# Turning the global group's keys with VectorE and GpSimd instead of TensorE in a two-layer attention trunk

## The chip, the cores and the metric

One core of one Trainium2 chip runs the whole program. The metric is device time in microseconds (us) of one execution; less is better. Engines: TensorE (PE; its weight loads are PEld), VectorE (DVE), ScalarE (ACT), GpSimd (POOL) and SyncE (SP), which issues the DMAs.

## What is computed

Two layers over 256 tokens of width 1024, float32. A layer projects the normed input to queries, keys and values of two head groups, rotates queries and keys, does attention in each group, norms both outputs, projects them back, and adds; then a SwiGLU feed-forward part of width 2816 follows in the same way.

```
proj = rms_norm(x, g_attn_pre) @ w_in + b_in
mq, mk, mv, sq, sk, sv = split(proj)          # q and k get rotary positions
mo = rms_norm(moba_attention(mq, mk, mv), g_moba_out)       # 8 heads of 64
so = rms_norm(swa_sink_attention(sq, sk, sv, sinks), g_swa_out)  # 8 q heads, 2 kv heads
x = x + rms_norm(concat([mo, so]) @ w_out, g_attn_post)
h = rms_norm(x, g_ffn_pre)
x = x + rms_norm((silu(h @ w_gate) * (h @ w_up)) @ w_down, g_ffn_post)
```

With 256 tokens and blocks of 256 keys there is no earlier block to select, so the global group ("MoBA") is plain causal attention over 256 keys. The local group ("SWA") has a window of 128 and a sink per head.

## The kernel before, in words

**Tokens** lie on the partitions in two tiles, t = 0 and 1, of 128. **Weights** stream from HBM in 46 blocks per layer of 1 MB (blocks 0 to 8 the input projection, 9 to 12 the output projection, then gate, up and down). Each block goes into one of three `raw` places (`load_block` on SP, L345, which waits until the block three before it was split), is rounded to `w_h` by ACT (`hi`, L532) and gets its remainder `w_l = raw - w_h` from DVE (`lo`, L790); there are four places of `w_h`/`w_l`. PE then makes three products per pair of tiles, high by high, high by low and low by high (`multiply`, L1146). `after(L, b)` on ACT and DVE stands for the splitting of the block that takes the place of block b, which is b + 4: `after(L, 3)` is block 7.

**The order of work** is written out by hand, one program per engine, in order; the engines meet at semaphores only. Projections are named by ci: 0 the local keys and values, 1 the local queries, 2 the global keys, 3 the global queries, 4 the global values. `project` (L839, DVE) adds the bias and calls `rotate` (L860, DVE), whose four operations (L877, L878, L881, L883) read and write SBUF. The result `roped[ci, t]`, tokens on partitions, must be turned to features on partitions: `qk` on PE makes four transposes against the identity into bank 6 (`transpose`, L1212, operation at L1216) and `keep_qk` on ACT (L597) copies the bank to `kT` or `qT`.

**Attention** goes in three rounds per group (t = 0; t = 1 with the first two pairs of heads; t = 1 with the other two). A round is `scores` (PE, L1228), `maxima` (DVE, L886, operations at L902), `exps` (ACT, L606), `probs_transposed` (PE), `keep_probsT` (ACT, L621), `values` (PE, L1250), and after the last round of a tile `normalise` (DVE, L913), `sum_o` (ACT, L638), `rms_o` (POOL, L486, two operations at L489 and L490), `scale_o` (DVE, L928) and `mix` (PE). In this text the first, second and third local rounds are (SWA, 0), (SWA, 1), (SWA, 2), and the global ones (MOBA, 0) to (MOBA, 2); PE has the products of blocks 5 to 12 between them.

**POOL** is otherwise idle in the attention part. In the feed-forward part it has the second half of a turn that the change reuses: DVE transposes 32x32 squares (`squares_f`, L976, operation at L983), and POOL copies each square to its partition block in 16 copies of 32 partitions (`exchange`, L494, operation at L502).

The buffer `gain_b` holds one row of 1024 gains on every partition: `g_attn_post` from the start of a layer (used first in `scale_y`, L936, after the output projection) and `g_ffn_post` from block 24 on. The order on DVE around the change, before, is this:

```
if L == 0: ... normalise(L, SWA, 0); maxima(L, SWA, 1); project(L, 2, 0)
else:      ... project(L, 2, 0); after(L, 2); normalise(L, SWA, 0); maxima(L, SWA, 1)
project(L, 2, 1)
if L: after(L, 3)
project(L, 3, 0)
maxima(L, SWA, 2)
if L == 0: after(L, 3)
scale_o(L, SWA, 0)
after(L, 4)
project(L, 3, 1)
after(L, 5)
maxima(L, MOBA, 0)
```

L == 0 is called layer one here, L == 1 layer two.

Of the kernel before, what the change touches and what calls it, by code (L numbers as in the profile page):

```python
# [25 lines left out]
P = 128  # L26
D = 1024
T = 2
# [117 lines left out]
for j in range(2):  # L146
    HOLDS[4 + j].append(("ht", 0, j, 1))
    for g in (SWA, MOBA):
        for r in range(3):
            HOLDS[4 + j] += [("scores", g, r, j), ("pt", g, r, j)]  # L150
    HOLDS[4 + j].append(("ht", 1, j, 1))
HOLDS[6] += [("ht", 0, 0, 0), ("qk", 0, 0), ("qk", 1, 0), ("qk", 0, 1), ("qk", 1, 1), ("qk", 2, 0), ("qk", 2, 1),
             ("qk", 3, 0), ("qk", 3, 1), ("mix", SWA, 0), ("mix", SWA, 1), ("mix", MOBA, 0), ("mix", MOBA, 1),
# [5 lines left out]
def trunk(nc, x_in, b_in, g_attn_pre, g_attn_post, g_moba, g_swa, sinks_in,  # L159
# [3 lines left out]
    with ExitStack() as ctx:  # L163
# [3 lines left out]
        def sem(name):  # L167
            return ctx.enter_context(nc.semaphore(name))
# [28 lines left out]
        squares = [work[:, 2 + t, :] for t in range(T)]  # L197
        crossed = [work[:, 4 + t, :] for t in range(T)]
# [66 lines left out]
        squares_ready = [sem(f"squares_ready{t}") for t in range(T)]  # L265
        crossed_in = [sem(f"crossed_in{t}") for t in range(T)]
# [72 lines left out]
        def _(sp):  # L339
# [46 lines left out]
            for L in range(depth):  # L386
                for b in range(RAW + 1, NB):
                    load_block(L, b)
                    if b == 6:
                        place_free(rows_ready, ROWS.done(L, (0, 1)))  # L390
                        sp.dma_start(gain_a[:, 0:GROUP], broadcast(g_moba[L], GROUP)).then_inc(gain_a_in, 16)
                        sp.dma_start(gain_a[:, GROUP:D], broadcast(g_swa[L], GROUP)).then_inc(gain_a_in, 16)

                        sp.dma_start(gain_b[:], broadcast(g_attn_post[L], D)).then_inc(gain_b_in, 16)
                    if b == 7:
                        projected(L, 0, 1)
                        load_bias(L, 2)
                    if b == 9:
                        projected(L, 1, 1)
                        load_bias(L, 3)  # L400
                    if b == 11:
                        projected(L, 2, 1)
                        load_bias(L, 4)
                    if b == 15:
                        projected(L, 4, 1)
                        sp.dma_start(gain_ffn, broadcast(g_ffn_pre[L], D)).then_inc(gain_ffn_in, 16)
                    if b == 24:
                        place_free(x_ready, X_READY.done(L, (0, 1)))
                        sp.dma_start(gain_b[:], broadcast(g_ffn_post[L], D)).then_inc(gain_b_in, 16)
# [21 lines left out]
        def _(pool):  # L431
# [73 lines left out]

            pool.wait_ge(const_ready, 8)
            rms_x(0, 0, 0)
            rms_x(0, 0, 1)
            for L in range(depth):
                rms_o(L, SWA, 0)  # L510
                rms_o(L, SWA, 1)
# [19 lines left out]
        def _(act):  # L531
# [65 lines left out]
            def keep_qk(L, ci, t):  # L597
# [3 lines left out]
                dst = (kT[SWA], qT[SWA], kT[MOBA], qT[MOBA])[ci]  # L601
# [70 lines left out]
            for L in range(depth):  # L672
# [27 lines left out]
                keep_qk(L, 2, 0)  # L700
                exps(L, SWA, 2)
                sink_exps(L, 1)
                keep_qk(L, 2, 1)
# [76 lines left out]
        def _(dve):  # L780
# [79 lines left out]
            def rotate(L, ci, t, n):  # L860
# [6 lines left out]
                if (ci, t) in ((2, 1), (3, 0), (3, 1)):  # L867
                    past = {(2, 1): (1, 0), (3, 0): (1, 1), (3, 1): (2, 0)}[ci, t]
                    held = BANK_OF[("qk", *past)]
                    dve.wait_ge(full[held], HELD[held].done(L, ("qk", *past)))  # L870
# [5 lines left out]
                                     for m in (stage, rope_tmp))  # L876
# [7 lines left out]
                                        ALU.add).then_inc(rotated, 1)  # L884

# [120 lines left out]
            for L in range(depth):  # L1006
                if L == 0:
# [11 lines left out]
                    project(L, 2, 0)  # L1019
                else:  # L1020
# [10 lines left out]
                    project(L, 2, 0)  # L1031
                    after(L, 2)
# [3 lines left out]
                if L:  # L1036
                    after(L, 3)
                project(L, 3, 0)
                maxima(L, SWA, 2)
# [93 lines left out]
        def _(pe):  # L1133
# [94 lines left out]
            def scores(L, g, r):  # L1228
# [4 lines left out]
                for name in (last_q, last_k):  # L1233
                    landed(L, name)
# [74 lines left out]
            for L in range(depth):  # L1309
# [40 lines left out]
                qk(L, 2, 0)  # L1350
# [4 lines left out]
                qk(L, 2, 1)  # L1355
# [114 lines left out]
```

## Time and profile before

| what | value |
|---|---|
| median of three runs | 577.75 us (577.18 to 577.88) |
| the profiled execution | 577.79 us |
| its span | 575.92 us |
| granted TensorE clock over the span | 1.0 of full speed |
| layer one's attention stage | about 21 to 100 us |
| layer two's attention stage | about 300 to 380 us |

The span is the time between the first and the last instruction of the profiled execution; its own time also has what lies around it. Times in the profile count from the start of the span. Durations of PE's matmuls overlap, as they are pipelined, so the distance between two starts tells more than a duration. A busy operation's line is that of a helper where one is called: L793 is the remainder of a weight block, L1216 any transpose on PE, L902 any row maximum.

### The profile page before, as it was taken

To read this page: it belongs to the slowest core of one execution; us is meant where nothing else is said; L and a number is where in the kernel's file an instruction comes from. 1 tells how busy PE (TensorE), PEld (TensorE's weight loads), DVE (VectorE), ACT (ScalarE), POOL (GpSimd) and SP (SyncE) were. 2 spreads that over 40 slices of the span, in tenths; PEclk is the share of its full clock that TensorE was granted. 3 is DMA by queue.
4 is the path that set the end of the run, shared out by engine and by line. 5 is a ranking of instruction groups with operands and counts; after the bars stand their busy time and mean duration, and the time that the engine had idled before them with its cause. 6 is when DMAs were issued, how large, how long until landed. Compare 5 with 4: busy or idle time off the path is not lost.

```text
span 575.9 us, 8312 instructions
## 1 busy us (share of the span) xinstructions
PE 567.1 (98%) x3108; PEld 467.3 (81%) x3108; DVE 374.5 (65%) x485; ACT 293.3 (51%) x419; POOL 231.1 (40%) x452
## 2 busy tenths in 40 slices
PE   8999999999999999999999999999999999999996
PEld 5878877888888889888888888778888888898884
DVE  5889875946746747265597987576746646545632
ACT  6575765755354453154556655674554354425420
POOL 1200001516797797810120000043297797799000
PEclk9999999999999999999999999999999999999999
DMA  8953633528555560579266443516575455252701
GB/s 295 384 186 155 237 147 110 215 95 314 220 216 177 191 209 20 210 261 322 80 239 200 171 164 122 208 39 255 212 263 182 183 212 181 119 220 80 286 1 73
DMA packets 18584, 107.31 MB, mean 186 GB/s; under 512 B 2800, under 2 KB 3056, under 8 KB 7024
## 3 DMA queue, kind: packets, MB, share of 16 engines
q1 hardware_dynamic: 18544, 106.78, 50.6%
q8 instruction: 25, 0.41, 0.3%
q14 instruction: 15, 0.12, 0.1%
HBM read 105.72 MB, written 1.05 MB: 185 GB/s over the span
## 4 chain that ended last, share of the span: by engine, by line
PE 91%; DVE 5%; ACT 1%; DMA 1%; issue 1%; DVEq 0%; SPq 0%; POOLq 0%; POOL 0%; ACTq 0%
PE bank L1176 82%; PE bank L1216 4%; PE bank L1268 2%; PE bank L1241 2%; PE bank L1201 2%; DMA raw<-in_w_blocks 1%; DVE w_l L793 1%; DVE bank L902 1%; DVE work L855 1%; DVE work L877 0%; DVE work L943 0%; DVE work L878 0%; ACT work L593 0%; DVE work L922 0%; ACT actT_h L558 0%
## 5 line engine op out<-in xcount | busy, mean ns | idle before, releaser
L793 DVE TENSOR_TENSOR w_l<-raw,w_h 128x2048 fp32r<-128x2048 f32 x90 | 206.4, 2302 | 115.1 <-ACT w_h L544 115.0
L1176 PE MATMUL bank<-w_h,actT_h 128*128 128x512 f32 (+1 forms) x600 | 230.3, 384 | 0.1
L544 ACT ACTIVATE w_h<-raw 128x2048 fp32r<-128x2048 f32 x90 | 171.8, 1914 | 111.3 <-PE bank L1176 87.9
L1176 PE MATMUL bank<-w_h,actT_l 128*128 128x512 f32 (+1 forms) x600 | 225.6, 376 | 0.0
L1176 PE MATMUL bank<-w_l,actT_h 128*128 128x512 f32 (+1 forms) x600 | 225.2, 375 | 0.0
L502 POOL COPY work<-work 32x128 f32<-32x128 f32 (+1 forms) x384 | 189.4, 493 | 75.4 <-DVE work L983 59.6
L1176 PEld LDWEIGHTS bank<-w_h,actT_h 128*128 128x128 f32 x600 | 113.1, 188 | 22.8 <-DVE actT_l L823 1.8
L1176 PEld LDWEIGHTS bank<-w_h,actT_l 128*128 128x128 f32 x600 | 113.0, 188 | 21.0
L1176 PEld LDWEIGHTS bank<-w_l,actT_h 128*128 128x128 f32 x600 | 113.2, 189 | 18.7
L489 POOL TENSOR_TENSOR norms<-norms,constants 128x1 f32<-128x1 f32 x8 | 1.5, 192 | 147.7 <-ACT bank L641 147.7
L1176 PE MATMUL bank<-w_h,fT_h 128*128 128x512 f32 x160 | 49.4, 390 | 0.0
L1176 PE MATMUL bank<-w_l,fT_h 128*128 128x512 f32 x160 | 49.3, 389 | 0.0
L1176 PE MATMUL bank<-w_h,fT_l 128*128 128x512 f32 x160 | 49.3, 389 | 0.0
L615 ACT ACTIVATE work<-bank,neg_max 128x128 f32<-128x128 f32 (+1 forms) x64 | 25.9, 425 | 24.6 <-DVE neg_max L902 24.5
L479 POOL TENSOR_TENSOR norms<-norms,constants 128x1 f32<-128x1 f32 x8 | 6.7, 837 | 71.4 <-ACT work L593 71.4
L1176 PEld LDWEIGHTS bank<-w_l,fT_h 128*128 128x128 f32 x160 | 30.0, 188 | 6.3
L1176 PEld LDWEIGHTS bank<-w_h,fT_l 128*128 128x128 f32 x160 | 30.0, 188 | 6.2
L1176 PEld LDWEIGHTS bank<-w_h,fT_h 128*128 128x128 f32 x160 | 29.8, 188 | 6.0
L1216 PE MATMUL bank<-ident,work 128*128 128x128 f32 x228 | 32.5, 274 | 0.7 <-ACT work L615 0.5
L1216 PEld LDWEIGHTS bank<-ident,work 128*128 128x128 f32 x228 | 26.6, 140 | 7.8 <-ACT work L615 1.9
L579 ACT ACTIVATE fT_h<-work 128x512 fp32r<-128x512 f32 x20 | 12.5, 624 | 40.1 <-POOL work L502 40.1
L653 ACT ACTIVATE work<-bank,norms 128x512 f32<-128x512 f32 (+1 forms) x24 | 15.4, 650 | 22.2 <-PE bank L1176 22.2
(77 smaller groups left out, 401.7 us busy)
## 6 DMA issues: line engine op xcount, KB each, us to landing
raw<-in_w_blocks SPq DMA_DIRECT2D x90, 1024.0 KB, 4.9
bias<-in_b_in SPq DMA_DIRECT2D x8, 256.0 KB, 6.0
raw<-in_w_blocks SPq DMA_DIRECT2D x3, 512.0 KB, 8.8
x<-in_x SPq DMA_DIRECT2D x2, 512.0 KB, 9.1
gain_b<-in_g_attn_post SPq DMA_DIRECT2D x2, 512.0 KB, 7.7
bias<-in_g_ffn_pre SPq DMA_DIRECT2D x2, 512.0 KB, 5.6
gain_b<-in_g_ffn_post SPq DMA_DIRECT2D x2, 512.0 KB, 5.8
work<-in_x_first_transposed SPq DMA_DIRECT2D x1, 516.0 KB, 3.4
```

Source lines behind the costliest of these rows:

```text
L479: link(L, nc.gpsimd.tensor_tensor(ss_y[:, t, 0:1], ss_y[:, t, 0:1], eps, ALU.add))
L502: ins = nc.gpsimd.tensor_copy(crossed[t][32 * j:32 * j + 32, i * n:(i + 1) * n], squares[t][32 * i:32 * i + 32, j * n:(j + 1) * n])
L544: nc.scalar.activation(w["h"][:, slot(b), :], raw[:, r, :], ACT.Copy).then_inc(hi_ready, 1)
L579: nc.scalar.activation(f_part("h", c, t), f_view(c, t), ACT.Copy).then_inc(f_hi_ready, 1)
L615: last = nc.scalar.activation(probs[:, j, n * keys:(n + 1) * keys], bank[4 + j][:, n * keys:(n + 1) * keys], ACT.Exp, bias=neg_max[:, g, t ...
L653: nc.scalar.activation(silu[t][:, 0:n], bank[b][:, 0:n], ACT.Silu, scale=rstd_x[:, t:t + 1]).then_inc(drained[b], 1)
L793: nc.vector.tensor_tensor(w["l"][:, slot(b), :], raw[:, slot(b, RAW), :], w["h"][:, slot(b), :].bitcast(F32), ALU.subtract).then_inc(lo_re ...
L1176: ins = nc.tensor.matmul(bank[BANK_OF[name]][:, 0:n], left[s][:, at + k, tokens(t)], right[r][:, k, c * BANK:c * BANK + n], start=first an ...
L1201: ins = nc.tensor.matmul(bank[BANK_OF[name]][:, 0:n], actT[s][:, k, tokens(t)], right[r][:, k, :], start=first, stop=last and (s, r) == pr ...
L1216: ins = nc.tensor.transpose(out_[:, q * P:(q + 1) * P], src(q), ident[:])
L1241: ins = nc.tensor.matmul(bank[4 + j][:, n * keys:(n + 1) * keys], qT[g][side, i, tokens(t)], kT[g][side, i if g == MOBA else 0, 0:keys], s ...
L1268: ins = nc.tensor.matmul(bank[b][rows, h * HEAD:(h + 1) * HEAD], probsT[:, j, at + side * HEAD:at + (side + 1) * HEAD], v[g][:, kb, cols], ...
```

## The change

The global keys, projection 2, no longer go through PE and ACT. For each tile t:

- DVE gets `square_k`, right after the rotation (or, for t = 1, later): one 128x512 transpose of 32x32 squares from `roped[2, t]` into `k_squares[t]`, which is one half of `gain_b`.
- POOL gets `cross_k`: 16 copies of 32 partitions by four rows of 32 elements, from `k_squares[t]` to `kT[MOBA]`. `cross_k(L, 0)` stands ahead of `rms_o(L, SWA, 0)`, `cross_k(L, 1)` ahead of `rms_o(L, SWA, 1)`. After each, POOL waits for its own last copy.
- PE's `qk(L, 2, t)` and ACT's `keep_qk(L, 2, t)` are taken out; the global scores wait for `k_crossed`.
- The rotation of (3, 1) waits for the first transpose on DVE, where it waited for `qk(2, 0)`.
- The load of `g_attn_post` into `gain_b` moves on SP from behind block 6 to behind block 11 and the fourth bias, and waits there for both crossings of the layer.
- In layer one `maxima(L, SWA, 2)` moves ahead of `project(L, 3, 0)`; `square_k(L, 1)` follows it. In layer two it stays where it was, with `square_k(L, 1)` behind it.

```diff
@@ -149,8 +149,7 @@
...
     HOLDS[4 + j].append(("ht", 1, j, 1))
-HOLDS[6] += [("ht", 0, 0, 0), ("qk", 0, 0), ("qk", 1, 0), ("qk", 0, 1), ("qk", 1, 1), ("qk", 2, 0), ("qk", 2, 1),
-             ("qk", 3, 0), ("qk", 3, 1), ("mix", SWA, 0), ("mix", SWA, 1), ("mix", MOBA, 0), ("mix", MOBA, 1),
+HOLDS[6] += [("ht", 0, 0, 0), ("qk", 0, 0), ("qk", 1, 0), ("qk", 0, 1), ("qk", 1, 1), ("qk", 3, 0), ("qk", 3, 1), ("mix", SWA, 0), ("mix", SWA, 1), ("mix", MOBA, 0), ("mix", MOBA, 1),
              ("ht", 1, 0, 0)]
@@ -195,6 +194,7 @@
...
         squares = [work[:, 2 + t, :] for t in range(T)]
+        k_squares = [gain_b[:, t * GROUP:(t + 1) * GROUP] for t in range(T)]
         crossed = [work[:, 4 + t, :] for t in range(T)]
@@ -263,6 +263,8 @@
...
         squares_ready = [sem(f"squares_ready{t}") for t in range(T)]
+        k_squares_ready = sem("k_squares_ready")
+        k_crossed = sem("k_crossed")
         crossed_in = [sem(f"crossed_in{t}") for t in range(T)]
@@ -390,8 +392,6 @@
...
                         sp.dma_start(gain_a[:, GROUP:D], broadcast(g_swa[L], GROUP)).then_inc(gain_a_in, 16)
-
-                        sp.dma_start(gain_b[:], broadcast(g_attn_post[L], D)).then_inc(gain_b_in, 16)
                     if b == 7:
@@ -401,6 +401,8 @@
...
                         load_bias(L, 4)
+                        place_free(k_crossed, T * (L + 1))
+                        sp.dma_start(gain_b[:], broadcast(g_attn_post[L], D)).then_inc(gain_b_in, 16)
                     if b == 15:
@@ -503,11 +505,29 @@
...
+            def cross_k(L, t):
+
+                pool.wait_ge(k_squares_ready, T * L + t + 1)
+                if t == 0:
+                    pool.wait_ge(rstd_x_ready, R_X.done(L, (0, 1)))
+                else:
+                    pool.wait_ge(rstd_o_ready, R_O.done(L, (SWA, 0)))
+                square = k_squares[t].rearrange("p (i c b) -> p i c b", i=4, b=32)
+                for a in range(4):
+                    for c in range(4):
+                        at = t * P + 32 * a
+                        ins = nc.gpsimd.tensor_copy(kT[MOBA][32 * c:32 * c + 32, :, at:at + 32],
+                                                    square[32 * a:32 * a + 32, :, c, :])
+                ins.then_inc(k_crossed, 1)
+                pool.wait_ge(k_crossed, T * L + t + 1)
+
             pool.wait_ge(const_ready, 8)
...
             for L in range(depth):
+                cross_k(L, 0)
                 rms_o(L, SWA, 0)
+                cross_k(L, 1)
                 rms_o(L, SWA, 1)
@@ -598,7 +618,7 @@
...
                 act.wait_ge(full[b], HELD[b].done(L, ("qk", ci, t)))
-                dst = (kT[SWA], qT[SWA], kT[MOBA], qT[MOBA])[ci]
+                dst = {0: kT[SWA], 1: qT[SWA], 3: qT[MOBA]}[ci]
                 n = dst.shape[1]
@@ -697,10 +717,8 @@
...
                 keep_probsT(L, SWA, 1)
-                keep_qk(L, 2, 0)
                 exps(L, SWA, 2)
                 sink_exps(L, 1)
-                keep_qk(L, 2, 1)
                 keep_probsT(L, SWA, 2)
@@ -866,8 +884,11 @@
...
                     past = {(2, 1): (1, 0), (3, 0): (1, 1), (3, 1): (2, 0)}[ci, t]
-                    held = BANK_OF[("qk", *past)]
-                    dve.wait_ge(full[held], HELD[held].done(L, ("qk", *past)))
+                    if past == (2, 0):
+                        dve.wait_ge(k_squares_ready, T * L + 1)
+                    else:
+                        held = BANK_OF[("qk", *past)]
+                        dve.wait_ge(full[held], HELD[held].done(L, ("qk", *past)))
                 dve.wait_ge(drained[b], HELD[b].done(L, ("proj", ci, t)) + 1)
@@ -882,6 +903,11 @@
...
                                         ALU.add).then_inc(rotated, 1)
+
+            def square_k(L, t):
+
+                dve.wait_ge(rotated, turned(L, (2, t)))
+                nc.vector.transpose(k_squares[t], roped[2, t]).then_inc(k_squares_ready, 1)
@@ -1017,6 +1043,7 @@
...
                     project(L, 2, 0)
+                    square_k(L, 0)
                 else:
@@ -1029,14 +1056,20 @@
...
                     project(L, 2, 0)
+                    square_k(L, 0)
                     after(L, 2)
...
                 project(L, 2, 1)
-                if L:
+                if L == 0:
+                    maxima(L, SWA, 2)
+                    square_k(L, 1)
+                    project(L, 3, 0)
+                else:
                     after(L, 3)
-                project(L, 3, 0)
-                maxima(L, SWA, 2)
+                    project(L, 3, 0)
+                    maxima(L, SWA, 2)
+                    square_k(L, 1)
                 if L == 0:
@@ -1230,8 +1263,11 @@
...
                 last_q, last_k = (("qk", 1, t), ("qk", 0, t)) if g == SWA else (("qk", 3, t), ("qk", 2, t))
-                for name in (last_q, last_k):
-                    landed(L, name)
+                landed(L, last_q)
+                if g == SWA:
+                    landed(L, last_k)
+                else:
+                    pe.wait_ge(k_crossed, T * L + t + 1)
                 for j in range(2):
@@ -1347,12 +1383,10 @@
...
                 probs_transposed(L, SWA, 1, 1)
-                qk(L, 2, 0)
                 values(L, SWA, 1, 0)
...
                 multiply(L, 1, 5)
-                qk(L, 2, 1)
                 multiply(L, 1, 6, (0,))
```

## Rows read from the trace of the kernel before

**Rows 1.** The page: busy time (us, share, instructions), and the chain by engine.
```profile
PE 567.1 (98%) x3108; PEld 467.3 (81%) x3108; DVE 374.5 (65%) x485; ACT 293.3 (51%) x419; POOL 231.1 (40%) x452
PE 91%; DVE 5%; ACT 1%; DMA 1%; issue 1%; DVEq 0%; SPq 0%; POOLq 0%; POOL 0%; ACTq 0%
```
**Rows 2.** The chain in order of time, layer one: start us, us, what.
```profile
57.07 0.67 ACT work L615 x3
...
62.63 0.44 PE bank L1216 x4
```
**Rows 3.** Timeline of PE, layer one: start us, us, engine, line, operation, [idle before].
```profile
57.04 0.60 PE L1216 MATMUL bank<-ident,work 128*128 128x128 f32 x4
57.87 0.63 PE L1216 MATMUL bank<-ident,work 128*128 128x128 f32 x4 [0.23 <-ACT work L615]
...
59.72 0.40 PE L1176 MATMUL bank<-w_h,actT_h 128*128 128x512 f32 x1
```
**Rows 4.** Busy time by window: us, then PE, PEld, DVE, ACT, POOL, clock, DMA.
```profile
49.00:58.00 9.00, 8.75 (x77) 6.91 (x76) 8.56 (x20) 4.27 (x16) 1.07 (x2) 1.00 0.01 2
```
**Rows 5.** Timeline of DVE in the feed-forward part: the transpose and its successor.
```profile
132.81 0.70 DVE L983 STREAM_TRANSPOSE work<-work 128x512 f32<-128x512 f32 x1
133.44 0.70 DVE L973 SCALAR_TENSOR_TENSOR work<-bank,norms,work 128x512 f32<-128x512 f32 x1
```
**Rows 6.** Timeline of DVE, layer one, 51 to 59 us.
```profile
51.96 0.75 DVE L855 SCALAR_TENSOR_TENSOR work<-bank,norms,bias 128x512 f32<-128x512 f32 x1
...
54.81 0.49 DVE L902 CUSTOM_DVE_ANT_0 bank<-bank,masks,neg_sinks 128x256 f32<-128x256 f32 x1
...
56.69 2.29 DVE L793 TENSOR_TENSOR w_l<-raw,w_h 128x2048 fp32r<-128x2048 f32 x1
58.89 0.75 DVE L932 SCALAR_TENSOR_TENSOR work<-work,norms,gain_a 128x512 f32<-128x512 f32 x1
```
**Rows 7.** Timeline of DVE, ACT and PE, layer one, 66 to 81 us.
```profile
66.82 0.29 DVE L902 CUSTOM_DVE_ANT_0 bank<-bank,masks 128x128 f32<-128x128 f32 x1
...
67.95 0.37 ACT L615 ACTIVATE work<-bank,neg_max 128x128 f32<-128x128 f32 x1
...
72.39 0.75 DVE L932 SCALAR_TENSOR_TENSOR work<-work,norms,gain_a 128x512 f32<-128x512 f32 x1 [1.83 <-POOL norms L490]
...
80.62 0.20 ACT L615 ACTIVATION_READ_ACCUMULATOR work<-bank,neg_max 128x1 f32 x1
...
80.96 0.63 PE L1216 MATMUL bank<-ident,work 128*128 128x128 f32 x4
```
**Rows 8.** Timeline of POOL's copies: alone (128 and 64 wide), beside subtractions.
```profile
141.15 3.27 POOL L502 COPY work<-work 32x128 f32<-32x128 f32 x10
...
239.07 3.51 POOL L502 COPY work<-work 32x64 f32<-32x64 f32 x13
...
528.97 4.45 POOL L502 COPY work<-work 32x64 f32<-32x64 f32 x2
```
**Rows 9.** Timeline of DVE: three subtractions in a row, copies beside, and none.
```profile
528.74 6.83 DVE L793 TENSOR_TENSOR w_l<-raw,w_h 128x2048 fp32r<-128x2048 f32 x3 [3.15 <-ACT w_h L544]
...
248.08 6.70 DVE L793 TENSOR_TENSOR w_l<-raw,w_h 128x2048 fp32r<-128x2048 f32 x3 [3.08 <-ACT w_h L544]
```
**Rows 10.** Timeline of DVE, ACT and PE, layer two, 321 to 341 us.
```profile
321.98 2.29 DVE L793 TENSOR_TENSOR w_l<-raw,w_h 128x2048 fp32r<-128x2048 f32 x1
...
337.45 0.21 ACT L615 ACTIVATION_READ_ACCUMULATOR work<-bank,neg_max 128x1 f32 x1
...
338.29 1.04 PE L1216 MATMUL bank<-ident,work 128*128 128x128 f32 x8
...
340.75 0.75 DVE L855 SCALAR_TENSOR_TENSOR work<-bank,norms,bias 128x512 f32<-128x512 f32 x1 [1.17 <-PE bank L1176]
```
**Rows 11.** Timeline, layer one: POOL's rms_o, SP's issue and ACT's conversion of block 12.
```profile
49.95 0.88 POOL L490 TENSOR_TENSOR norms<-norms,constants 128x1 f32<-128x1 f32 x1
...
66.99 0.33 SPq L349 DMA_DIRECT2D raw<-in_w_blocks  x1
...
83.94 1.90 ACT L544 ACTIVATE w_h<-raw 128x2048 fp32r<-128x2048 f32 x1
```

## The prediction

> **What bounds the kernel now.** The page comes first: TensorE (PE) is busy 98% of the span and the chain that ended last lies on it for 91%, VectorE (DVE) for 5% [rows 1]. So an edit pays only if it shortens PE's own work, and costs as soon as it makes PE wait. The chain in order of time is read next, for where it leaves PE: in layer one it runs over the exponentials of the third local round (ACT, 57.07) into a group of transposes at 57.87, and a group of four transposes costs the chain 0.44 [rows 2]. PE's timeline shows the same place: a wait of 0.23 at 57.87, then the block-7 product at 59.72 [rows 3]. The window table for 49 to 58 us shows why: DVE is busy 8.56 of 9.00 us and PE 8.75 of 9.00; GpSimd (POOL) has 1.07 [rows 4]. In this stage there are two engines with no slack, and the change takes work off one and gives work to the other.
>
> **What is removed.** Two groups of four transposes per layer, qk(2,0) and qk(2,1): 4 x 0.44 = 1.76 us of PE in all [rows 2]. Four copies kT<-bank on ACT go too; I cost them at nothing, since ACT's exponentials here wait for DVE's maxima, not for ACT.
>
> **What DVE gets, layer one.** A 128x512 transpose starts at 132.81 and the operation behind it at 133.44: 0.63 each [rows 5]. In the order of before, DVE rotates (2,0), (2,1), (3,0) (L855 at 51.96), does the maxima of the third local round at 54.81, the subtraction of block 7 at 56.69, and scale_o at 58.89, with no idle time between [rows 6]. The move puts the maxima ahead of rotation (3,0), so the exponentials end some 2.4 us earlier and the wait of 0.23 at 57.87 goes. But the subtraction of block 7 stands behind all of it in both orders: it comes 2 x 0.63 later, less about 0.13 that the rotation no longer waits at its start (my reading of the start at 51.96; the maxima now stand between it and the rotation before): 1.13. Block 7 is then ready at 56.69 + 2.29 + 1.13 = 60.11. PE was there at 59.72; without two groups (0.88) and the wait it would be there by 58.6. What is late next is therefore block 7, and PE starts it 0.4 us later than before, not 1.1 earlier: the transposes' whole saving in this layer turns into a wait.
>
> **Where the rest of the delay lands.** After it DVE has no slack: block 8, rotation (3,1), block 9, maxima of the first global round at 66.82; ACT's exponentials start at 67.95, right behind them; their row sums lead over POOL to scale_o at 72.39; then blocks 10 and 11 and the maxima of the second global round, whose exponentials end at 80.62 + 0.20 = 80.82, and PE's transposes of them start at 80.96 [rows 7]. The idle 1.83 ahead of 72.39 is itself a wait for that chain, so it absorbs nothing. PE thus takes the full DVE delay at 80.96, and all that follows is PE's.
>
> **What POOL's copies cost DVE.** POOL's copies of 32x128 run at 3.27 / 10 = 0.33 each alone, those of 32x64 at 3.51 / 13 = 0.27; but two copies beside subtractions took 4.45, 2.2 each: one copy per subtraction [rows 8]. Three subtractions with copies beside them took 6.83, three without 6.70: 0.04 each [rows 9]. I take the same for every DVE operation that reads two SBUF tiles (the four of a rotation, a subtraction, scale_o), and nothing for those that read PSUM or transpose. From the first transpose to the second global maxima layer one has 12 in three rotations, three subtractions and one scale_o beside copies: 16 x 0.04 = 0.64. The lower end is nothing; the upper is half the hold of a copy, 16 x 0.1 = 1.6, since a copy that is just running delays its neighbour by part of its 0.33. The Trainium skill, SBUF — State Buffer, section SBUF: two separate sides, says that the read interface shared by the two engines is an exclusive lock, held for the whole instruction, when a VectorE instruction has two SBUF inputs and a GpSimd one reads SBUF. By that rule POOL's 2.2 per copy follows, and the trace agrees; a VectorE operation would wait up to a whole 0.33 behind a copy, 16 x 0.17 = 2.7 on the mean instead of 0.64, and there the row of 0.04 speaks for less.
>
> **Layer two.** Its order is not moved. DVE's block-6 subtraction (321.98) follows the new transpose of (2,0), so the maxima of the third local round come 0.63 later, plus 6 x 0.04 for two subtractions and a rotation: 0.87. Their exponentials end at 337.45 + 0.21 = 337.66, now 338.53, and PE needs some 0.14 from there (80.82 to 80.96 above): 338.7. Before, the second four of PE's eight transposes at 338.29 started at about 338.7 [rows 10]. Two groups removed bring PE there up to 0.88 earlier, and it waits it off: 0.0, with another 0.1 for the transpose's own wait for its rotation. Behind it DVE has idled 1.17 until PE at 340.75 [rows 10], which takes up the second transpose. Layer two: +0.1.
>
> **POOL's own queue.** cross_k(0) starts when the transpose ends, about 49.5 in layer one: 16 x 0.33 = 5.3, and four of them stretched by a rotation, ends at 55.7. Behind it on POOL is rms_o(SWA,0), 0.88 at 49.95 before [rows 11], now to 57; DVE wants it for scale_o at 58.89 + 1.1 + 0.4 = 60.4. Cover 3.4. cross_k(1) follows and ends near 69 (one copy per subtraction); the second global round's scores need it near 77, and rms_o(SWA,1) is wanted about 73. On SP, the new wait for both copies stands ahead of the gain_b load and of weight block 12, issued at 66.99 before: now at 70, with 512 KB ahead of it. Block 12's conversion on ACT starts at 83.94 [rows 11]; a load lands in some 5 to 8 us. Costed at nothing; cover 6. The gain_b load of before at layer start was waited for by none.
>
> **The unknown price** is the new copy: it has 128 elements per partition in four rows of 32 at a stride. Ends: 0.33, the contiguous copy; and 0.33 + 3 x 0.21 = 0.96, if each row pays again what the rows of 0.33 and 0.27 leave as a fixed part (2 x 0.27 - 0.33). I take 0.33: same elements, one instruction. The Trainium skill, GPSIMD Engine Reference, section Performance pitfalls for Q7 kernels, says that small read commands cost about 102 cycles each that do not overlap, and that one four-dimensional pattern avoids it; as an estimate from that page, a row paid singly would make a copy about 0.59.
>
> **Sum.** 1.13 + 0.64 + 0.1 = +1.9. The profiled execution took 577.79 (span 575.92), 0.04 above the median of 577.75, so both scales agree: 577.75 + 1.9 = 579.6.
>
> **Rivals.**
> - *Half hidden:* POOL's copies don't slow DVE, and PE's place at 80.96 or DVE's start had some tenths of slack. The sum is 1.13 - 0.1 in layer two, down to 0.4 in all: 578.2 to 578.8. For it: 0.04 is a small number from long operations. Chance 0.22.
> - *Faster:* DVE's added work does not reach PE, which keeps its 1.76 and the 0.23: 575.8. Decided at block 7: the two transposes would have to cost DVE under 0.1 together. Rows 4, 5 and 6 speak against. Chance 0.06.
> - *Slow copies:* the strided copy costs over 0.53. Then rms_o(SWA,0) comes after 60.4 and DVE stands at scale_o with blocks 8 and 9 behind it. At 0.6 the first wait is about 1 and that for rms_o(SWA,1) about as much: 582; at 0.96, POOL is done at 67, block 8 is ready 7 later, and the second crossing costs the like again: over 590. Chance 0.08.
> - *Full lock:* a DVE operation with two SBUF inputs waits out the whole copy that is running, 0.17 on the mean of a 0.33 pitch. 16 x 0.17 = 2.7 in place of 0.64, layer two +0.8 more (6 x 0.13): 582.2 at most, 581.7 if layer two hides it. Chance 0.08, as three subtractions beside copies grew by 0.13 only [rows 9]. This is the skill's page on SBUF taken at its word (above).
> - *Forecast:* 0.56.
>
> A difference of 0.2%, 1.2 us, is about what a measurement of this kernel can tell from none. Below 578.9 the case counts as the same. Slower: the forecast but for a tail, the full lock and the slow copies: 0.69; same 0.24; faster 0.07. The range: the low end takes in most of the half-hidden case and a bit of gain, 577.6; the upper end the price of 1.6 for the contention and the slow copies at 0.6: 582.2.
>
> **What would show it.** Right: PE has a wait of about 1.5 ahead of block 7 near 60 and one of about 1.3 at the transposes of the second global round; the wait at 57.87 is gone; POOL copies of 0.28 alone, stretched to a DVE operation's length beside it; the layer one chain leaves PE for DVE's subtraction; layer two's third local transposes wait for ACT. Wrong: copies over 0.5; a DVE idle at scale_o until POOL; PE waiting for k_crossed at the global scores; ACT waiting for block 12; or PE ahead of 59.72 at block 7.

## The result, and the profile of the changed kernel

The changed kernel takes 579.72 us (median of 7 runs, 579.23 to 581.05) against 577.75 (7 runs): the ratio is 1.0036, 95% interval 1.0027 to 1.0045, so it is slower by about 2.0 us. The forecast was 579.6. The profiled execution took 580.33 with a span of 578.4. The traces of the kernels in this text reach their first local scores between 31.8 and 34.3 us, and a second profile of the changed kernel does so 0.6 later than its first, so the start of the span is no good zero. The two attention stages are measured here from PE's own starts, from its first local scores to the start of its third global scores. The two starts in layer one, of the kernel before (first fence) and of the changed one:

```profile
32.31 0.38 PE L1241 MATMUL bank<-kT,qT 64*128 64x128 f32 x2
...
85.81 0.49 PE L1241 MATMUL bank<-kT,qT 64*128 64x256 f32 x2
```
```profile
32.63 0.38 PE L1277 MATMUL bank<-kT,qT 64*128 64x128 f32 x2
...
88.01 0.49 PE L1277 MATMUL bank<-kT,qT 64*128 64x256 f32 x2
```

That is 53.50 before and 55.38 now: layer one costs 1.9. The changed kernel's stage starts 0.32 later (32.63 against 32.31); that is taken off where the text sets one of its times against one of before.

The page, and PE's waits in the changed kernel (columns: who waited for whom, us in total, times, longest):

```profile
PE 566.2 (98%) x3092; PEld 465.9 (81%) x3092; DVE 378.6 (65%) x489; ACT 291.6 (50%) x415; POOL 262.6 (45%) x516
PE 81%; DVE 11%; DMA 3%; ACT 2%; issue 2%; SPq 0%; POOL 0%; DVEq 0%; POOLq 0%; ACTq 0%
```
```profile
PE bank L1249 <- ACT work L635: 1.5, 3, 1.0
...
PE bank L1209 <- DVE w_l L811: 1.5, 1, 1.5
```

Against [rows 1], PE has 16 matmuls fewer (3092 for 3108) and the chain lies on DVE for 11% where it was 5%. PE's timeline in layer one:

```profile
50.52 0.30 PE L1304 MATMUL bank<-v_swa,work 128*64 128x64 f32 x3 [0.44 <-issue]
...
58.92 0.39 PE L1209 MATMUL bank<-w_h,actT_l 128*128 128x512 f32 x1
60.76 0.50 PE L1209 MATMUL bank<-w_h,actT_h 128*128 128x512 f32 x1 [1.45 <-DVE w_l L811]
...
83.15 0.30 PE L1249 MATMUL bank<-ident,work 128*128 128x128 f32 x1 [0.96 <-ACT work L635]
```

The wait at 57.87 of [rows 3] is gone. In its place PE waits 1.45 ahead of block 7, and 0.96 for the exponentials of the second global round, at 83.15 where [rows 7] have 80.96. The 0.44 at 50.52 is the place from which qk(2,0) was taken. The row names no releaser; what comes next on PE, the values of the second local round, needs ACT's copies of the probabilities. Those copies and the values in the kernel before (first fence), and the copies in the changed kernel:

```profile
49.49 1.09 ACT L631 ACTIVATE work<-bank 128x512 f32<-128x512 f32 x2
...
50.20 1.15 PE L1268 MATMUL bank<-v_swa,work 128*64 128x64 f32 x32
```
```profile
49.81 1.09 ACT L651 ACTIVATE work<-bank 128x512 f32<-128x512 f32 x2
```

The values start 0.71 behind the first copy in both kernels. So qk(2,0) stood in the shadow of that copy before, and taking it out gives PE nothing in layer one. DVE's timeline shows what came in between:

```profile
49.12 0.71 DVE L910 STREAM_TRANSPOSE gain_b<-work 128x512 f32<-128x512 f32 x1
...
50.57 0.81 DVE L898 TENSOR_TENSOR work<-work,sin 128x512 f32<-128x512 f32 x1
...
54.75 0.70 DVE L910 STREAM_TRANSPOSE gain_b<-work 128x512 f32<-128x512 f32 x1
...
58.34 2.37 DVE L811 TENSOR_TENSOR w_l<-raw,w_h 128x2048 fp32r<-128x2048 f32 x1
60.63 0.77 DVE L958 SCALAR_TENSOR_TENSOR work<-work,norms,gain_a 128x512 f32<-128x512 f32 x1
...
68.95 0.29 DVE L928 CUSTOM_DVE_ANT_0 bank<-bank,masks 128x128 f32<-128x128 f32 x1
```

Beside the two transposes, block 7's subtraction takes 2.37 where it took 2.29 [rows 6], and the first global maxima start at 68.95; less the later start of the stage (0.32) that is 1.8 after the 66.82 of [rows 7]. In the window from 49 to 58 us DVE is at 8.65 of 9.00 and POOL at 7.15, where it had 1.07 [rows 4]:

```profile
49.00:58.00 9.00, 8.56 (x74) 6.92 (x73) 8.65 (x22) 4.39 (x15) 7.15 (x20) 1.00 0.01 3
```

POOL's timeline (the first crossing, three of its copies, one beside block 8's subtraction), and SP's:

```profile
49.90 6.18 POOL L519 COPY kT<-gain_b 32x128 f32<-32x128 f32 x16 [24.46 <-DVE gain_b L910]
...
49.90 0.94 POOL L519 COPY kT<-gain_b 32x128 f32<-32x128 f32 x3 [24.46 <-DVE gain_b L910]
...
61.59 2.26 POOL L519 COPY kT<-gain_b 32x128 f32<-32x128 f32 x1
```
```profile
70.27 0.33 SPq L405 DMA_DIRECT2D gain_b<-in_g_attn_post  x1
70.70 0.37 SPq L351 DMA_DIRECT2D raw<-in_w_blocks  x1
```

A copy with four strided rows costs what a contiguous one does ([rows 8]: 0.33 from start to start; the three here end 0.94 after the first starts, which fits 0.33 and a last copy of 0.29). The crossing takes 6.18, one copy beside a subtraction 2.26, and the gain's load waits until 70.27. The Trainium skill, SBUF — State Buffer, section Who interferes with whom, says that "a DVE instruction with two SBUF inputs contends with a GpSimd instruction that reads SBUF". The copy of 2.26 beside block 8's subtraction agrees.

Layer two, DVE and PE:

```profile
321.31 0.75 DVE L873 SCALAR_TENSOR_TENSOR work<-bank,norms,bias 128x512 f32<-128x512 f32 x1 [0.68 <-DMA bias<-in_b_in]
...
341.11 0.30 PE L1249 MATMUL bank<-ident,work 128*128 128x128 f32 x1 [0.29 <-ACT work L635]
```

PE now waits for the third local exponentials, as forecast, and this stage costs 0.25 (from the first local to the third global scores 55.45, before 55.20). The wait for the bias at 321.31 is taken up below.

### The profile page after: what moved, and what is told of

The parts are those of the page before. It is cut to its first block, busy times and chain, and to the rows that moved or that the text cites. A ratio compares the mean times of both kernels' runs of the same rounds, so it can differ in the third digit from the quotient of the medians.

```text
span 578.4 us, 8350 instructions
## 1 busy us (share of the span) xinstructions
PE 566.2 (98%) x3092; PEld 465.9 (81%) x3092; DVE 378.6 (65%) x489; ACT 291.6 (50%) x415; POOL 262.6 (45%) x516
## 4 chain that ended last, share of the span: by engine, by line
PE 81%; DVE 11%; DMA 3%; ACT 2%; issue 2%; SPq 0%; POOL 0%; DVEq 0%; POOLq 0%; ACTq 0%
PE bank L1209 75%; DVE w_l L811 3%; PE bank L1249 3%; PE bank L1234 2%; DVE bank L928 1%; DMA bias<-in_b_in 1%; DMA raw<-in_w_blocks 1%; PE bank L1304 1%; DVE work L898 1%; DVE work L873 1%; PE bank L1277 1%; DVE work L899 1%; ACT work L635 1%; DVE work L904 1%; DVE work L958 0%
## 5 line engine op out<-in xcount | busy, mean ns | idle before, releaser
L504 POOL COPY work<-work 32x128 f32<-32x128 f32 (+1 forms) x384 | 184.0, 479 | 75.4 <-DVE work L1009 59.6
L519 POOL COPY kT<-gain_b 32x128 f32<-32x128 f32 x64 | 35.2, 550 | 57.9 <-DVE gain_b L910 55.3
L481 POOL TENSOR_TENSOR norms<-norms,constants 128x1 f32<-128x1 f32 x8 | 6.7, 836 | 76.8 <-ACT work L613 76.8
L1249 PE MATMUL bank<-ident,work 128*128 128x128 f32 x212 | 30.5, 275 | 1.8 <-ACT work L635 1.5
L1249 PEld LDWEIGHTS bank<-ident,work 128*128 128x128 f32 x212 | 24.7, 140 | 9.0 <-ACT work L635 3.3
L491 POOL TENSOR_TENSOR norms<-norms,constants 128x1 f32<-128x1 f32 x8 | 3.4, 429 | 55.0 <-ACT bank L661 54.9
```

Of the source, the lines that this page charges most:

```text
L481: link(L, nc.gpsimd.tensor_tensor(ss_y[:, t, 0:1], ss_y[:, t, 0:1], eps, ALU.add))
L504: ins = nc.gpsimd.tensor_copy(crossed[t][32 * j:32 * j + 32, i * n:(i + 1) * n], squares[t][32 * i:32 * i + 32, j * n:(j + 1) * n])
L519: ins = nc.gpsimd.tensor_copy(kT[MOBA][32 * c:32 * c + 32, :, at:at + 32], square[32 * a:32 * a + 32, :, c, :])
L1249: ins = nc.tensor.transpose(out_[:, q * P:(q + 1) * P], src(q), ident[:])
```

## The experiments

**Theory A**, that of the prediction: in layer one DVE has no slack, so whatever is added to it, the transposes and the contention with POOL's copies alike, becomes PE's waiting. Theory B: the copies cost DVE nothing. The table at the end of this section has all stage times; "L1" and "L2" in it are the stages measured as above.

Each ratio below is against runs of the kernel before in the same round; the table lists their medians too, which lie between 577.74 and 578.06.

**One copy per crossing, and small transposes.** Each takes most of one half of the added work away. Both leave out most of the turned keys; a constant written ahead of the first layer stands in for them.

```diff
-                for a in range(4):
-                    for c in range(4):
+                for a in range(3, 4):
+                    for c in range(3, 4):
```
```diff
-                nc.vector.transpose(k_squares[t], roped[2, t]).then_inc(k_squares_ready, 1)
+                nc.vector.transpose(k_squares[t][:, 0:32], roped[2, t][:, 0:32]).then_inc(k_squares_ready, 1)
```

> The changed kernel, but each crossing on GpSimd is one copy instead of sixteen, so most of the global keys are a constant set ahead (left out: 15 of 16 blocks of the turned keys); both transposes on VectorE stay. Theory A (layer one loses the whole delay of VectorE; of its 1.9 us some 0.9 are the transposes and some 0.85 the contention with the copies): 0.85 less in layer one and about 0.2 less in layer two, so 578.6 to 578.9, and the rotations and subtractions of layer one back at their durations of before. Theory B (the copies cost VectorE nothing, the transposes are all of it): 579.7 as the changed kernel.

> The changed kernel, but each transpose on VectorE turns 32 of 512 columns, the rest of the key squares being a constant set ahead (left out: 15 of 16 columns of the turn); all sixteen copies stay. Theory A: the two transposes of layer one shrink from about 0.63 to 0.1 to 0.2 each, so layer one is 0.9 less, layer two about 0.2 less: 578.4 to 578.8. Theory B (transposes are all of the loss): PE keeps its saving, about 576.5.

Measured: 578.65 with one copy (12 runs, ratio 1.0006, 0.9996 to 1.0015), 578.69 with small transposes (12 runs, 1.0010, 1.0000 to 1.0020). Layer one is 54.66 and 54.64 against 55.38: 0.7 less for either. Theory A's ranges held in both. DVE's timeline with one copy has block 7's and block 8's subtractions at their durations of before:

```profile
59.77 2.28 DVE L811 TENSOR_TENSOR w_l<-raw,w_h 128x2048 fp32r<-128x2048 f32 x1
...
62.63 2.29 DVE L811 TENSOR_TENSOR w_l<-raw,w_h 128x2048 fp32r<-128x2048 f32 x1
```

Theory B falls. A rival is that the shorter crossings bring POOL's later work forward; but in layer one DVE waits for POOL once in either kernel, 1.9 ahead of the second scale_o. So the price of contention in layer one is 0.72 (for 15 of the 16 copies of each crossing), and what the transposes and the two copies left cost is 54.66 - 53.50 = 1.16. The 0.74 of the other run is not the whole price of the transposes: those of 32 columns still take 0.13 each from start to start, and with less to do DVE comes to the third local maxima before their scores are there:

```profile
52.38 0.49 DVE L928 CUSTOM_DVE_ANT_0 bank<-bank,masks,neg_sinks 128x256 f32<-128x256 f32 x1 [0.30 <-PE bank L1278]
```

**Both at once.**

> The changed kernel with one copy per crossing and transposes of 32 columns (left out: nearly all of the turn of the global keys; constants stand in). What PE's saving of 1.76 is worth alone in this order. Theory A: layer one is bound by VectorE at the second global round, so it ends at 0 to 0.3 over the kernel before; layer two gains up to 0.6: 577.2 to 578.0. Rival (PE's work removed counts in full): 576.0.

Measured: 578.12 (12 runs, 1.0007, 0.9996 to 1.0017), just outside theory A's 577.2 to 578.0. Layer one is 54.16: 1.2 less than with the change, not 1.4, and still 0.7 over the kernel before, where theory A expected 0 to 0.3. DVE's timeline shows a wait of that size, ahead of the first of the moved maxima:

```profile
52.10 0.49 DVE L928 CUSTOM_DVE_ANT_0 bank<-bank,masks,neg_sinks 128x256 f32<-128x256 f32 x1 [0.60 <-PE bank L1279]
```

Ahead of rotation (3, 0), the third local maxima come before PE has written their scores, and DVE, the engine without slack, waits 0.60; the two small transposes add 0.13 each. In the changed kernel the whole first transpose and the slower rotation fill that wait.

**Without the move.** The order of before in layer one: rotation (3, 0), maxima, second transpose.

```diff
-                if L == 0:
-                    maxima(L, SWA, 2)
-                    square_k(L, 1)
-                    project(L, 3, 0)
-                else:
-                    after(L, 3)
-                    project(L, 3, 0)
-                    maxima(L, SWA, 2)
-                    square_k(L, 1)
+                if L:
+                    after(L, 3)
+                project(L, 3, 0)
+                maxima(L, SWA, 2)
+                square_k(L, 1)
```

> The changed kernel with the order of before in layer one: rotation of (3, 0), then the maxima of the third local round, then the second transpose. Theory A: block 7's subtraction and the maxima of the second global round, which set the end of layer one, come at the same time in both orders, so the same to 0.3 us: 579.4 to 580.0. PE then waits at the third local round's transposes by about 1.5, and hardly at block 7. Rival (the move gives what its wait was worth): 0.4 to 1.5 slower than the changed kernel, 580.1 to 581.2.

Measured: 579.92 (11 runs, 1.0039, 1.0026 to 1.0052), layer one 55.56 against 55.38. PE's waits:

```profile
PE bank L1245 <- ACT work L635: 2.8, 4, 1.2
```

The medians and their intervals overlap; the stage says that the move is worth 0.2 at most. It exchanges waits at the exponentials (2.8 in four, the longest 1.2, where theory A expected one of 1.5) for one at block 7.

**The first crossing's copies made twice** prices the queue behind POOL.

```diff
+                for a in range(4 if t == 0 else 0):
+                    for c in range(4):
+                        nc.gpsimd.tensor_copy(kT[MOBA][32 * c:32 * c + 32, :, P + 32 * a:P + 32 * a + 32],
+                                              square[32 * a:32 * a + 32, :, c, :])
```

> The changed kernel with the copies of tile 0 made twice (the first sixteen into the place of tile 1, which is overwritten later). Prices GpSimd's queue: the crossing of tile 0 has a cover of 3.4 us in layer one before scale_o must wait for rms_o behind it. Theory A: the copies take 5.5 to 8 us more, VectorE waits 4 to 5 us at scale_o in layer one with blocks 8 and 9 behind it, and 1 to 2.5 in layer two: 584 to 587. Rival (the queue behind GpSimd is off the path, only contention counts): 580 to 580.5.

Measured: 585.93 (4 runs, 1.0133, 1.0116 to 1.0151). DVE's scale_o in layer one:

```profile
65.30 0.86 DVE L962 SCALAR_TENSOR_TENSOR work<-work,norms,gain_a 128x512 f32<-128x512 f32 x1 [4.45 <-POOL norms L492]
```

The sixteen copies more take 8.15 on POOL, and rms_o ends 7.9 later than in the changed kernel; less the cover of 3.4, that is about the wait of 4.45. The queue is a real risk: beyond its cover, POOL's work in front of rms_o counts in full. The change stays under it.

**Block 7 first**, then **three moves** (block 7's subtraction early in layer one and behind the third local maxima in layer two, block 11's behind the second global maxima), and the same three moves on the kernel before as a control.

```diff
                 if L == 0:
                     maxima(L, SWA, 2)
+                    after(L, 3)
                     square_k(L, 1)
                     project(L, 3, 0)
...
-                if L == 0:
-                    after(L, 3)
                 scale_o(L, SWA, 0)
```

This is how three moves write it; block 7 first has this order in layer one, in other lines, and the change's order in layer two. Three moves also have the rest of the same branch turned for layer two (first diff), and block 11 in both layers (second). The control has the same orders without the `square_k` lines:

```diff
                 else:
-                    after(L, 3)
                     project(L, 3, 0)
                     maxima(L, SWA, 2)
+                    after(L, 3)
                     square_k(L, 1)
```
```diff
-                after(L, 7)
                 normalise(L, MOBA, 0)
                 maxima(L, MOBA, 1)
+                after(L, 7)
```

> The changed kernel, and in layer one block 7's subtraction on VectorE goes ahead of the second transpose and of rotation (3, 0). The wait of PE ahead of block 7 should vanish. Theory A: all of VectorE's delay still stands ahead of the maxima of the second global round, whose transposes then wait about 2.5 instead of 1, so no gain: 579.4 to 580.0. Rival (block 7 being late is the loss): the wait of 1.5 is given back, 578.0 to 578.6.

> The changed kernel, with block 7's subtraction as above in layer one, behind the third local maxima in layer two, and block 11's subtraction behind the maxima of the second global round in both layers (it is needed some 8 us later). Theory A: both of layer one's ties are loosened by 2.2 us against a delay of 1.9, so layer one ends 0.3 to 0.6 before the kernel before, and layer two keeps 0.5 to 0.9 of PE's saving: 576.3 to 577.1. Rival (another stage binds next, a weight block or the row sums): 577.5 or more.

> The control: the kernel before, keys still turned by PE, with the same three moves on VectorE. Theory A: the waits of before at the third local and second global rounds of layer one were 0.4 and 0.1, and no more than that is to be had: 577.1 to 577.6, above the moves on the changed kernel by 0.4 or more. Rival (the moves alone make the gain, the turn none): as far below the kernel before as the other.

Measured: block 7 first 579.65 (7 runs, 1.0032, 1.0021 to 1.0044), layer one 55.31. The wait of 1.45 is gone and the time is not: PE waits 1.19 ahead of block 8 and 1.10 at the second global round, where theory A expected about 2.5 at the latter alone. Three moves: 578.13 (12 runs, 1.0010, 0.9998 to 1.0021), layer one 54.04; theory A's 576.3 to 577.1 missed. The same moves on the kernel before: 577.11 (12 runs, 0.9993, 0.9981 to 1.0005), layer one 52.91. That is in its range, but it was to lie 0.4 or more above the other kernel and lies 1.0 below. The moved maxima make DVE wait 0.63 there too, and it costs nothing, as PE is at work for 35.99 of the 36 us from 50 to 86. PE's timeline with three moves on the changed kernel shows where it fell short, at block 8:

```profile
63.02 0.50 PE L1208 MATMUL bank<-w_h,actT_h 128*128 128x512 f32 x1 [1.21 <-DVE w_l L811]
```

**A fourth move**, block 8's subtraction ahead of the second transpose and scale_o behind rotation (3, 1), in layer one only, on both kernels. In layer two the three lines taken out below keep their order.

```diff
                     maxima(L, SWA, 2)
                     after(L, 3)
-                    square_k(L, 1)
                     project(L, 3, 0)
...
-                scale_o(L, SWA, 0)
-                after(L, 4)
-                project(L, 3, 1)
+                    after(L, 4)
+                    square_k(L, 1)
+                    project(L, 3, 1)
+                    scale_o(L, SWA, 0)
```

> The changed kernel with the three moves, and in layer one also block 8's subtraction ahead of the second transpose, and scale_o behind rotation (3, 1). The three moves left PE a wait of 1.2 ahead of block 8. Theory A: that was the next tie, and PE now runs layer one with no wait over 0.3: 0.8 to 1.2 less than with the three moves, from the first transpose to the last matmul 539.6 to 540.1 against 540.9 of the kernel before; median 576.5 to 577.2. Rival (a fourth tie, such as the rotation (3, 1) or the row sums over GpSimd, takes it): 577.7 or more.

> The control: the kernel before with the same four moves. PE had waits of 0.3 in all in the attention stages with three moves, so nothing is left: the same as with three, 577.0 to 577.4, some 0.4 above the other kernel of this pair. Rival (the fourth move gains here too): under 576.8.

Measured: 578.18 on the changed kernel (11 runs, 1.0000, 0.9990 to 1.0010), layer one 54.01, no less than with three, so theory A's 576.5 to 577.2 missed; 577.09 on the kernel before (12 runs, 0.9982, 0.9972 to 0.9992), layer one 52.89, the same as with three, as expected, but again below the other kernel and not above it. On the changed kernel the wait only went on to the first global round:

```profile
71.85 0.63 PE L1251 MATMUL bank<-ident,work 128*128 128x128 f32 x4 [0.37 <-ACT work L635]
73.25 0.63 PE L1251 MATMUL bank<-ident,work 128*128 128x128 f32 x4 [0.77 <-ACT work L635]
```

The window table from 50 to 72 us says what stands in the way. With four moves DVE is busy 21.48 of 22.00 on the changed kernel (first line; 21.48 too without any move, 21.54 with three), and 19.81 on the kernel before (second line; 20.00 without any move):

```profile
50.00:72.00 22.00, 21.18 (x173) 17.08 (x172) 21.48 (x49) 10.86 (x30) 17.28 (x34) 1.00 0.32 108
```
```profile
50.00:72.00 22.00, 21.99 (x182) 18.33 (x182) 19.81 (x47) 13.15 (x37) 0.80 (x2) 1.00 0.45 156
```

Theory A's account of the changed kernel holds; its claim that moving three operations would set PE free does not. Three moves do take 1.34 off layer one of the changed kernel, and 0.59 off that of the kernel before; the fourth takes nothing more off either. That no order could help is not shown, only that these three did not. The kernel before with the moves is the best version of the study, and it keeps the keys on PE: with four its interval (0.9972 to 0.9992) lies below the kernel before. With three it reaches to 1.0005, but by the stages the two are alike.

**The gain's load.** In the trace of before, DVE waited in layer two for the bias of projection 2, which took 8.0 to land:

```profile
319.19 0.75 DVE L855 SCALAR_TENSOR_TENSOR work<-bank,norms,bias 128x512 f32<-128x512 f32 x1 [0.80 <-DMA bias<-in_b_in]
```

Most kernels with the later gain load did not show that. Theory C: the early load of gain_b delays that bias.

```diff
                         load_bias(L, 4)
+                        sp.dma_start(gain_b[:], broadcast(g_attn_post[L], D)).then_inc(gain_b_in, 16)
```

This is on the kernel before, with the load's line behind block 6 taken out.

> The kernel before, with only the load of the attention gain moved behind block 11 and its bias, as the change does, but without a wait for a crossing. In the trace of before, the bias of projection 2 in layer two landed 8.0 us after its issue and VectorE waited 0.8 for it; in most traces with the later gain load it landed in 6.2 us and nobody waited. Theory C: the early gain load delays that bias, so here it lands in about 6.2 us and VectorE's wait is gone; PE is not bound by VectorE there in this kernel, so the time stays: 577.5 to 578.1. Rival (chance of the run): it lands in about 8 us and the wait of 0.4 to 0.8 stays.

> The changed kernel once more, unaltered, for a second profile. In its first profile the bias of projection 2 in layer two took 7.9 us and VectorE waited 0.7 for it, which six other kernels with the later gain load did not show. Theory C: the first profile was the exception, here the wait is gone and layer two, from its first to its last scores, takes 54.9 to 55.1 instead of 55.45 (before: 55.20). Rival: the wait belongs to this kernel and layer two takes 55.4 or more. Median 579.3 to 580.0.

Measured: 577.74 (11 runs, 0.9995, 0.9983 to 1.0006) and 580.17 (5 runs, 1.0042, 1.0029 to 1.0055), the latter just above its expected range. The DMA issues of 309 to 318 us, the bias in the kernel before, in the one with only this load moved, and in the changed kernel's first and second profile:

```profile
bias<-in_b_in SPq DMA_DIRECT2D x1, 256.0 KB, 8.0
```
```profile
bias<-in_b_in SPq DMA_DIRECT2D x1, 256.0 KB, 6.4
```
```profile
bias<-in_b_in SPq DMA_DIRECT2D x1, 256.0 KB, 7.9
```
```profile
bias<-in_b_in SPq DMA_DIRECT2D x1, 256.0 KB, 6.3
```

With the later load the bias lands in 6.4 and DVE's wait is gone; the time of that kernel stays, as PE is not bound by DVE there. In the second profile of the changed kernel layer two is 54.94 instead of 55.45. Over all profiles, the bias landed in 7.6 to 8.0 in the three kernels with the early load, and with the later load in 6.2 to 6.7 in nine of eleven; the other two are the changed kernel's first profile, 7.9, and the changed kernel with four moves, 7.5. So the slow bias goes with the early load in these traces, and it can occur without it. SP's issue of the bias took 1.34 to 1.45 in the three and 0.37 in the eleven. How the early load acts on a bias issued 10 us later stays open: it was issued at 300.91 and took 6.9 to land, so it had landed by 311.18, when the bias was issued. In layer one of the kernel before the bias behind the early load was issued in 0.36 and landed in 6.3.

The stages (us between starts on PE's timeline), the whole from the first local scores of layer one to the last matmul, the medians, and last the median of the kernel before in the same round. A median is compared with the one beside it; across rounds the stages are the better measure:

| kernel | L1 | L2 | whole | median | before beside it |
|---|---|---|---|---|---|
| before | 53.50 | 55.20 | 537.51 | 577.75 | 577.75 |
| changed, first and second profile | 55.38, 55.40 | 55.45, 54.94 | 539.68, 539.06 | 579.72, 580.17 | 577.75, 577.81 |
| one copy per crossing | 54.66 | 54.62 | 538.09 | 578.65 | 578.01 |
| small transposes | 54.64 | 54.65 | 538.10 | 578.69 | 578.01 |
| both | 54.16 | 54.65 | 537.57 | 578.12 | 577.74 |
| without the move | 55.56 | 54.93 | 539.31 | 579.92 | 578.01 |
| double first crossing | 60.29 | 55.85 | 544.94 | 585.93 | 578.01 |
| block 7 first | 55.31 | 54.99 | 539.04 | 579.65 | 577.74 |
| changed, three moves | 54.04 | 54.56 | 537.37 | 578.13 | 577.74 |
| before, three moves | 52.91 | 55.18 | 536.83 | 577.11 | 577.74 |
| changed, four moves | 54.01 | 54.56 | 537.30 | 578.18 | 578.06 |
| before, four moves | 52.89 | 55.17 | 536.85 | 577.09 | 578.06 |
| before, later gain load | 53.51 | 55.21 | 537.47 | 577.74 | 577.81 |

## Why the prediction came out as it did

- **What bounds, and that PE's saving turns into a wait:** as forecast, with two small misses inside that nearly cancel. PE was to wait about 1.5 ahead of block 7 and 1.3 at the second global round; it waits 1.45 and 0.96. Block 7 was to be ready at 60.11 and was at 58.34 + 2.37 - 0.32 = 60.39, since the contention, which this step of the prediction left out, falls in part ahead of it. And PE came there later than was thought: the prediction counted both groups of transposes, 0.88, but qk(2,0) had cost nothing in layer one, as ACT's copy of the probabilities covered it. So PE's start of block 7 moved by 0.7 and not by 0.4, and that the wait came out at 1.45 is luck in part.
- **DVE's delay in layer one:** forecast 1.13 + 0.64 = 1.77 at the second global round, measured 1.9. The transposes' term stands: with one copy per crossing layer one costs 1.16. The copies' term was a little low, 0.72: the 0.04 per operation came from long subtractions in a row. Block 7's subtraction took 0.08 more, and the first product of a rotation 0.81 where before it took 0.69.
- **What the move does:** half told. The wait at 57.87 went, but the moved maxima can now wait for PE's scores (0.60 where DVE has less to do). The prediction took the move as having no cost; without it the kernel is 0.2 slower at most.
- **The price of a strided copy:** 0.33, the end that was taken. The Trainium skill, GPSIMD Engine Reference, section Performance pitfalls for Q7 kernels, says that one four-dimensional pattern avoids the cost of many small reads, and the trace agrees; the estimate of 0.59 for rows paid singly does not apply. POOL's first crossing was to end at 55.7 and the second near 69; less the 0.32 of the later start they end at 55.8 and about 70.
- **POOL's queue and SP's:** covered, as costed. Block 12 went out at 70.70 (forecast 70).
- **The full lock:** on the side of POOL, whose copy is held for a whole subtraction (2.26), it is what the trace shows, and so far the Trainium skill, SBUF — State Buffer, section SBUF: two separate sides, agrees; on DVE's side the whole copying costs 0.7 in layer one, not 2.7. Its time was also added up wrongly: 577.75 + 1.13 + 2.7 + 0.1 + 0.8 is 582.5, not 582.2. And half the hold of a copy of 0.33 is the 0.17 used there, not the 0.1 of the upper end for the contention.
- **Layer two:** forecast +0.1; the two profiles have +0.25, with a wait of DVE for the bias, and -0.26 without one. The step that failed is the gain's load, costed at nothing because none waited for it: in the kernel before, DVE had waited 0.8 for a bias behind it, and the prediction took the times behind that wait as given. Most kernels with the later load lose the wait, and DVE then brings the third local maxima only 0.5 later than before, counted from the first scores (24.00 against 23.47), where 0.87 was forecast and 1.07 came with the wait. That this is all of the -0.26 is argued from two profiles, not shown by an edit.

The sum came within 0.1 of the measured median. That is closer than the measurement itself (its interval is 1.6 to 2.6 us slower) and closer than the terms: that for layer one was 0.1 low, and that for layer two lies between what its two profiles gave. The mechanism is right in layer one; the last tenth is luck.

## What to carry to other kernels

Work taken off the busiest engine pays only where the engines that feed it have slack in that stretch; read the busy time of the window, not of the span (65% for DVE over the span, 95% from 49 to 58 us). Work taken from a place where the busiest engine was about to wait anyway gives nothing back, so look at what releases the next operation there. When a feeding engine is full over twenty microseconds, moving its operations may only move the wait; and the control with the same moves on the old kernel tells what the moves are worth (0.6 us in layer one) and what the change costs behind them (1.1). Beside two-input operations on VectorE, count GpSimd's copies as a cost on both sides.

## What was not expected of the hardware

A GpSimd copy of four strided rows of 32 elements took the same 0.29 us as one of 128 contiguous elements. The copies of the two crossings delayed VectorE by nothing to 0.12 per operation with two SBUF inputs, 0.72 in all in layer one, while a copy beside a subtraction was held for its whole duration, 2.26 for 0.29. And in layer two all three kernels with the early load of 512 KB had a slower bias of 256 KB some 10 us behind it, 7.6 to 8.0 us against 6.2 to 6.7 in nine of the eleven profiles without it. Why is open.
